# A decoder layer on eight cores: three projections turned from plain float32 products into three-pass split products with stationary weights, and the stores put behind the last load

## The edit

`wo`, `xq0/1` and `xo0/1` become split products. Their 12 ring slots are split in 24 chunks of 128x1024 (ScalarE high, VectorE low), with four buffers for high parts in place of two from `wo0` on. The moving side holds the high and low parts of the 72 token columns (74 with the scale and offset) side by side. For each block of 128 output columns and each block of 128 rows there are two matmuls: high weights with both parts (144 or 148 columns), and low weights with the high part (72 or 74). The two halves of a result are added when it is read. `wo` has the weights stationary, so its result is no longer turned. The mixer's and attention's transposed results and h times scale are split by ScalarE and VectorE. Weights of the three are laid out by quads of row blocks. The seven stores of states, keys and values move from between the weight loads to behind the last. Some tiles get other places, and a few steps of the plan move.

```diff
@@ -66,7 +66,7 @@
 
 ITEMS = [(f"k{h}", 4) for h in range(HEADS)] + [(f"v{h}", 4) for h in range(HEADS)] + [("q", 4)] \
     + [("glu_gate", 4), ("glu", 4), ("og", 4), ("ga", 8), ("gb", 8)] \
-    + [(f"mk{i}", 4) for i in range(4)] + [("mv0", 4), ("branch_conv", 4), ("branch_delta", 4), ("mv1", 4), ("wo", 8)] \
+    + [(f"mk{i}", 4) for i in range(4)] + [("mv0", 4), ("branch_conv", 4), ("branch_delta", 4), ("mv1", 4), ("wo0", 4), ("wo1", 4)] \
     + [("mv2", 4), ("xq0", 4), ("xq1", 4), ("mv3", 4), ("xo0", 4), ("xo1", 4), ("ff1_0", 4), ("ff1_1", 4)] \
     + [(f"ffr{q}", 8) for q in range(1, QUARTERS)]
 ORDER = [name for name, _ in ITEMS]
@@ -102,21 +103,33 @@
 
 
 CHUNKS_OF = {name: [i] for i, name in enumerate(WINDOWS)}
-CHUNKS_OF |= {name: [len(WINDOWS) + 2 * i, len(WINDOWS) + 2 * i + 1] for i, name in enumerate(MEMORY)}
-
+_n = len(WINDOWS)
+for _name in ORDER:
+    if _name in MEMORY or _name in SPLIT:
+        CHUNKS_OF[_name] = list(range(_n, _n + (2 if _name in MEMORY else 4)))
+        _n += len(CHUNKS_OF[_name])
+DENSE = _n
+GROWN_HI = CHUNKS_OF["wo0"][0]
+HI_PARTS = 4
+assert GROWN_HI % HI_PARTS == 0
+
+
+LAST_SLICE = {_c: (_name, 2 * _j + 1 if _name in MEMORY else _j)
+              for _name, _chunks in CHUNKS_OF.items() if _name not in WINDOWS for _j, _c in enumerate(_chunks)}
 SPLIT_AT = {}
 for _name, _chunks in CHUNKS_OF.items():
     for _j, _c in enumerate(_chunks):
         if _name in WINDOWS:
             if _c >= 2:
                 SPLIT_AT.setdefault((WINDOWS[_c - 2], 3), []).append(_c)
-        else:
+        elif _c < GROWN_HI:
             _prev = ORDER[ITEM[_name] - 1]
             _at = (_prev, 1 if _j == 0 else 3) if _prev in MEMORY else (_prev, SLICES[_prev] - 2)
             SPLIT_AT.setdefault(_at, []).append(_c)
-
-
-DENSE = 2 * len(MEMORY) + len(WINDOWS)
+        else:
+            SPLIT_AT.setdefault(LAST_SLICE[_c - {0: 2, 1: 2, 2: 3, 3: 3}.get(_c - GROWN_HI, HI_PARTS)], []).append(_c)
+
+
 FF_SLOT0 = FIRST_SLOT["ffr1"]
 SPLIT_AT |= {("ff1_0", 0): [DENSE], ("ff1_0", 3): [DENSE + 1], ("ff1_1", 3): [DENSE + 2]}
 LEAD = 3
@@ -151,10 +164,9 @@
     return sum(n for _, n in ITEMS[:ITEM[name] + 1]) - sum(x for x in PLAN if isinstance(x, int))
 
 
-PLAN += [upto("mv1") - 1, ("mixt", 0, 2), 1]
-PLAN += [upto("wo") + 1, ("wot", 0, 2)]
+PLAN += [upto("mv1") - 2, ("mixt", 0, 2), 2]
 PLAN += [upto("xq0") - 2, ("lnst", 0, 1)]
-PLAN += [upto("xq0") + 2, ("sc", 0, 1)]
+PLAN += [upto("xq0") + 3, ("sc", 0, 1)]
 PLAN += [upto("xq1") + 2, ("sc", 1, GROUPS), ("pt", 0, 1), 1, ("pt", 1, GROUPS), 1, ("av", 0, GROUPS), ("aot", 0, GROUPS)]
 PLAN += [upto("ff1_0") - 2, ("lnst", 1, 2)]
 PLAN += [upto("ffr1"), ("resid", 0, 1), ("ff2", 0, 1), ("hidt", 0, 2), ("ff2", 1, 2), 8, ("ff2", 2, 3), ("hidt", 2, 4), ("ff2", 3, 4), 8,
@@ -212,7 +224,7 @@
     places = [("ring", 8 * i) for i in range(RING)] + [("kth", 0), ("vf", 0), ("ktail", 0), ("vb", 0)]
     ring = [at(f"ring{i}", reg, [P, SLOT], kib) for i, (reg, kib) in enumerate(places)]
     ring_lo = [parts(f"ring_lo{i}", reg, [P, SLOT], kib) for i, (reg, kib) in enumerate(places)]
-    w_hi = [parts(f"w_hi{i}", "whi", [P, KB * P], 4 * i) for i in range(2)]
+    w_hi = [parts(f"w_hi{i}", "whi", [P, KB * P], 4 * i) for i in range(2)] + [parts(f"w_hi{i}", "x", [P, KB * P], 16 + 4 * i) for i in (2, 3)]
     x, x_hi = at("x", "x", [P, KB, WINDOW]), parts("x_hi", "x", [P, KB, 2 * SPAN], 17)
 
     x_lo = [parts(f"x_lo{i}", "mem", [P, 2, 2 * SPAN], i * 16 * SPAN / 1024)[:] for i in range(3)]
@@ -339,6 +353,19 @@
     def blocks_of(name, a, b):
         return unit(name)[0].rearrange("p (i t) -> p i t", t=P)[:, :, a:b]
 
+    def pairs_of(name, n):
+        b = 2 * (ITEM[name] % 2)
+        return flat[:, 512 * b:512 * b + D_MODEL].rearrange("p (b c) -> p b c", c=512)[:, :, 0:4 * n].rearrange("p b (j c) -> p b j c", j=2)
+
+    def in_pairs(a):
+        return a.rearrange("p (b j) t -> p b j t", b=2)
+
+    def attended(g):
+
+        first, n, cols = (0, X_HEADS, slice(OWN, TOK)) if g == SAMPLES else (4 * g, 2, slice(0, OWN))
+        dst = [aot[:, first:first + 2 * n, i, cols].rearrange("p (h d) t -> p d h t", d=2) for i in range(2)]
+        return dst, bank("aot", g)[:, 0:2 * P].rearrange("p (d h t) -> p d h t", d=2, h=n)[:, :, :, 0:cols.stop - cols.start]
+
     def item_done(name):
 
         if is_window(name) and int(name[1]) % 2 == 0:
@@ -414,12 +446,17 @@
             return slot, ring[BUFFER[slot]][:], ring_lo[BUFFER[slot]][:], ff_hi[(n - DENSE) % FF_PARTS][:]
         name = next(i for i, chunks in CHUNKS_OF.items() if n in chunks)
         slot, half = FIRST_SLOT[name], (n % 2 if n >= len(WINDOWS) else int(name[1]) % 2)
+        high = w_hi[n % 2 if n < GROWN_HI else n % HI_PARTS][:]
+        if name in SPLIT:
+            slot += (n - CHUNKS_OF[name][0]) // 2
+            of = lambda buf: buf.rearrange("p (k c) -> p k c", c=4 * P)
+            return slot, *(of(buf[BUFFER[slot]][:])[:, 2 * half:2 * half + 2] for buf in (ring, ring_lo)), of(high)
 
         def of(buf):
             k = buf.rearrange("p (k c) -> p k c", c=2 * P)
             return k[:, 4 * half:4 * half + 4] if name[:2] == "mv" else k[:, :, half * P:(half + 1) * P]
 
-        high = w_hi[n % 2][:].rearrange("p (k c) -> p k c", c=2 * P if name[:2] == "mv" else P)
+        high = high.rearrange("p (k c) -> p k c", c=2 * P if name[:2] == "mv" else P)
         return slot, of(ring[BUFFER[slot]][:]), of(ring_lo[BUFFER[slot]][:]), high
 
 
@@ -543,19 +580,19 @@
             load(cv[:], A["v"], "cache_loaded")
 
         later("glu", memory_tokens)
-        later("wo", caches)
+        later("wo0", caches)
         later("ffr1", params)
-        later("xq0", lambda: store("qlast", qlast[:], (S("qlast_made"), len(WINDOWS)), Q_TAPPED))
-        later("xq0", lambda: store("pconv", u[:, :, OWN:UP], (S("u_ready"), 2)))
-        later("xq0", lambda: store("sconv", u[:, :, UP + DEC_SEQ:U_N]))
-        later("xq0", lambda: store("pdelta", sp[:], (S("state_new"), CHUNKS)))
-        later("xq0", lambda: store("sdelta_out", ss[:], (S("sstate_new"), 1)))
-        later("xq1", lambda: store("mk", mk[:, :, 0:MEM_OWN], emptied("mk3")))
-        later("ff1_0", lambda: store("mv", mv[0:MEM_OWN, 0], emptied("mv3"), emptied("mv2")))
         for s in range(RING, SLOTS):
             for f in late.get(s, ()):
                 f()
             load_w(s)
+        store("pdelta", sp[:], (S("state_new"), CHUNKS))
+        store("sdelta_out", ss[:], (S("sstate_new"), 1))
+        store("mk", mk[:, :, 0:MEM_OWN], emptied("mk3"))
+        store("mv", mv[0:MEM_OWN, 0], emptied("mv3"), emptied("mv2"))
+        store("pconv", u[:, :, OWN:UP], (S("u_ready"), 2))
+        store("sconv", u[:, :, UP + DEC_SEQ:U_N])
+        store("qlast", qlast[:], (S("qlast_made"), len(WINDOWS)), Q_TAPPED)
         for i, cols in enumerate(HALVES):
             sp_q.wait_ge(S("y_done"), i + 1)
             sp_q.dma_start(A["y"][:, cols], y[:, cols]).then_inc(S("stored"), 16)
@@ -737,6 +775,23 @@
                     ins = T.matmul(out[:, j * P:j * P + n], lhsT=w[:, kb], rhs=rhs(kb), start=(kb == 0), stop=(kb == KB - 1))
                 if j % 2:
                     ins.then_inc(S("slot_used"), 1)
+                yield
+
+        def split_blocks(name, rhs, n, ready):
+
+            out = unit(name)
+            for i, chunk in enumerate(CHUNKS_OF[name]):
+                _, _, low, high = split_chunk(chunk)
+                pe.wait_ge(*low_made(chunk))
+                for kb in (2 * i, 2 * i + 1):
+                    ready(kb)
+                    both, hi = rhs(kb)[:].rearrange("p s t -> p (s t)"), rhs(kb)[:, 0]
+                    for j in range(4):
+                        o = out[j // 2][:, (j % 2) * 2 * n:(j % 2 + 1) * 2 * n]
+                        cols = slice(j * P, (j + 1) * P)
+                        T.matmul(o, lhsT=high[:, kb % 2, cols], rhs=both, start=(kb == 0 and j % 2 == 0), stop=False)
+                        ins = T.matmul(o[:, 0:n], lhsT=low[:, kb % 2, cols], rhs=hi, start=False, stop=(kb == KB - 1 and j % 2 == 1))
+                ins.then_inc(S("slot_used") if i % 2 else S("first_half"), 1)
                 yield
 
         def own_rows(out, stationary, kb, w, start, stop):
@@ -879,17 +934,17 @@
                 return row_item(name, from_t(zt), range(CT), lambda kb: (pe.wait_ge(*prepared("zt_pad")), pe.wait_ge(S("z_conv"), kb + 1)))
             if name == "branch_delta":
                 return row_item(name, from_t(zt), range(CT, KB), lambda kb: pe.wait_ge(S("z_delta"), 1))
-            if name == "wo":
-                return row_item(name, from_t(mixt), range(KB), lambda kb: [pe.wait_ge(*w) for i in range(2) for w in bank_read("mixt", i)])
+            if name in ("wo0", "wo1"):
+                return split_blocks(name, lambda kb: mixt[:, kb], TOK, lambda kb: pe.wait_ge(S("mixt_lo"), 2))
             if name in ("xq0", "xq1"):
-                return four_blocks(name, lambda kb: hg[:, kb], P, lambda kb: h_ready(0, kb))
```

(130 more changed lines are left out.)

18 lines of the change are left out of this document (7 added, 11 removed).

## What the kernel has to compute

```python
mk, mv = jnp.split(mem_prompt @ w_mem_kv[l], 2, axis=-1)
proj = x @ p['w_in']
...
mixed = jax.nn.sigmoid(g_a) * br_a + jax.nn.sigmoid(g_b) * br_b
h = layer_norm(DEEPNORM_ALPHA * x + mixed @ p['w_o'], p['ln1_g'], p['ln1_b'])
xq = (h @ p['w_xq']).reshape(B, L, X_HEADS, X_HEAD_DIM)
sc = jnp.einsum('blhd,bmhd->bhlm', xq, mem_k.astype(xq.dtype)).astype(jnp.float32) * (X_HEAD_DIM ** -0.5)
pr = jax.nn.softmax(sc, axis=-1).astype(h.dtype)
xo = jnp.einsum('bhlm,bmhd->blhd', pr, mem_v.astype(h.dtype)).reshape(B, L, D_MODEL) @ p['w_xo']
h = layer_norm(DEEPNORM_ALPHA * h + xo, p['ln2_g'], p['ln2_b'])
ff = jnp.square(jax.nn.relu(h @ p['w_ff1'])) @ p['w_ff2']
y = layer_norm(DEEPNORM_ALPHA * h + ff, p['ln3_g'], p['ln3_b'])
```

## The kernel as it stood

| | |
|---|---|
| median of 3 runs | 430.96 us (428.33 to 431.93) |
| the profiled execution | 428.55 us |
| its span, slowest core (4) | 426.5 us |
| spans of all cores | 417.6 to 426.5 us |
| busy, PE / DVE / ACT / POOL | 397.4 / 236.6 / 192.6 / 130.5 us |
| DMA | 88.52 MB, mean 208 GB/s; 4416 of 18081 packets under 512 B |
| chain that ended last | PE 62%, DVE 12%, DMA 12%, ACT 10% |

### One profiled run, no edit

How to read it: one execution, slowest core, us unless ns; L and a number is a source line. 1 busy time by engine, 2 the same in 40 slices (tenths; PEclk the granted TensorE clock), 3 DMA queues, 4 the chain that set the end, 5 groups by cost and what they waited for, 6 DMA issues and landing times.

```text
span 426.5 us, 7463 instructions; the slowest of 8 cores (417.6 to 426.5 us)
## 1 busy us (share of the span) xinstructions
PE 397.4 (93%) x2954; PEld 323.6 (76%) x2954; DVE 236.6 (55%) x409; ACT 192.6 (45%) x326; POOL 130.5 (31%) x136
## 2 busy tenths in 40 slices
PE   5999999898989999999989997999999789999993
PEld 1599999898848879569977555997899567677761
DVE  1466977985583341433561402254115699898964
ACT  2349798375012626112562112242005676786731
POOL 3022421849999993954400100041000000000000
PEclk9799999999999999999999998999999999999998
DMA  6972320945670111461399999993899989999900
GB/s 165 308 239 101 99 100 28 290 178 200 210 277 8 56 44 57 151 221 68 115 287 332 342 216 225 280 346 114 278 291 351 328 312 294 315 326 338 383 3 28
DMA packets 18081, 88.52 MB, mean 208 GB/s; under 512 B 4416, under 2 KB 6720, under 8 KB 8064
## 3 DMA queue, kind: packets, MB, share of 16 engines
q1 hardware_dynamic: 18048, 88.05, 64.7%
HBM read 86.80 MB, written 1.24 MB: 206 GB/s over the span
## 4 chain that ended last, share of the span: by engine, by line
PE 62%; DVE 12%; DMA 12%; ACT 10%; issue 2%; SPq 0%; DVEq 0%; ACTq 0%
PE bank L782 31%; PE bank L915 14%; DMA ring<-w 9%; PE bank L737 7%; PE bank L745 4%; DMA x<-xT 3%; PE bank L751 2%; DVE ring_lo L1585 2%; DVE values L1611 2%; ACT keys_by_token L1421 1%; DVE inverse_t L1828 1%; ACT w_hi L1337 1%; PE bank L810 1%; ACT ff_hi L1337 1%; ACT a_in L1449 1%
## 5 line engine op out<-in xcount | busy, mean ns | idle before, releaser
L1585 DVE TENSOR_TENSOR ring_lo<-ring,ff_hi 128x2048 fp32r<-128x2048 f32 x28 | 63.7, 2290 | 13.4 <-ACT ff_hi L1337 13.3
L1337 ACT ACTIVATE ff_hi<-ring 128x2048 fp32r<-128x2048 f32 x28 | 53.2, 1913 | 14.7 <-PE bank L782 10.0
L1337 ACT ACTIVATE w_hi<-ring 128x1024 fp32r<-128x1024 f32 x24 | 24.9, 1052 | 56.2 <-DMA ring<-w 27.3
L622 POOL TENSOR_TENSOR ring_lo<-ring,w_hi 128x1024 fp32r<-128x1024 f32 x11 | 26.2, 2384 | 63.1 <-ACT w_hi L1337 63.1
L782 PE MATMUL bank<-x_hi,w_hi 128*128 128x260 f32 x128 | 37.5, 293 | 0.0
L782 PE MATMUL bank<-x_lo,w_hi 128*128 128x260 f32 x128 | 36.4, 284 | 0.0
L782 PE MATMUL bank<-x_hi,ring_lo 128*128 128x260 f32 x128 | 36.4, 284 | 0.0
L1585 DVE TENSOR_TENSOR ring_lo<-ring,w_hi 128x1024 fp32r<-128x1024 f32 x13 | 15.7, 1223 | 32.7 <-ACT w_hi L1337 32.5
L615 POOL TENSOR_TENSOR conv_out<-conv_out,conv_tap 128x408 f32<-128x408 f32 x30 | 32.2, 1075 | 2.4
L737 PE MATMUL bank<-x_own,ring 128*128 128x96 f32 (+1 forms) x256 | 30.2, 274 | 0.0
L737 PE MATMUL bank<-h_times_g,ring 128*128 128x128 f32 x256 | 29.8, 276 | 0.1
(11 more groups left out here) (332 smaller groups left out, 901.3 us busy)
## 6 DMA issues: line engine op xcount, KB each, us to landing
ring<-w SPq DMA_DIRECT2D x75, 1024.0 KB, 10.1
x<-xT SPq DMA_DIRECT2D x4, 544.0 KB, 11.3
ring<-w SPq DMA_DIRECT2D x2, 512.0 KB, 9.5
mem<-memT SPq DMA_DIRECT2D x1, 1024.0 KB, 10.8
cache_k<-kT SPq DMA_DIRECT2D x1, 1024.0 KB, 23.3
cache_v<-v SPq DMA_DIRECT2D x1, 1024.0 KB, 25.3
consts<-cst SPq DMA_DIRECT2D x1, 540.0 KB, 8.8
g<-g SPq DMA_DIRECT2D x1, 288.0 KB
```

The source lines that it names most:

```text
L622: G.tensor_tensor(low, w, high.bitcast(f32), sub).then_inc(low_made(n)[0], 1)
L1337: A_(high, w, ACT.Copy).then_inc(S("w_hi"), 1)
L1585: TT(low, w, high.bitcast(f32), sub).then_inc(low_made(n)[0], 1)
```

## Measured

New time over old: 1.0439, so slower.

The changed kernel takes 449.4 us (median of 4 runs: 448.12, 449.15, 449.65 and 502.13) against 430.7 before: a ratio of 1.0439 with a 95% interval of 1.0382 to 1.0496. The changed kernel is 18.7 us slower where 3.5 us less were forecast. Spans of the eight cores are 437.1 to 447.6 us, where they were 417.6 to 426.5.

The account below looks back on a forecast made before the run. TensorE was taken to bound the kernel first, with transfers pacing the waits soon after. 7 us back, 2.5 us more matmul and 1 us for new steps gave 3.5 us less: 427 us, between 419 and 443.

Parts of the forecast that it names:

- The price of a split pair: Three products: 144 and 72 columns each cost about as much as 256 (120 ns), about 15 us per weight.
- the 2.5 forecast: Mixer output: from 12.1 us, plus 0.7 for six turned blocks, to 15, some 2.5 us more.
- The clock: Three split products: matmul times of about 15 us per weight, with no term for a lower clock.
- The sum: Whole kernel: 7 us back, 2.5 us more matmul, 1 us for new steps, so 3.5 us less.
- The way to the other side: Split matmuls under 256 columns need four passes; 192 pairs add 23 us, about 450 us; slower by over 1%: 0.24.
- 1 us for new steps: Between the products: queries split after the residual and two banks added, 1 us more.
- Transfers: Stores behind the last load: feed-forward weights 8 us earlier or more, returning TensorE idle time, 7 us in all.

## Review

### Why the prediction was wrong

**The main cause.** The mixer output ran at half clock on seven of eight cores: 64 pairs of matmuls of 144 and 72 columns took 25.1 to 25.6 us there, and 15.0 on the one core that kept 2.4 GHz, so some 10 us of the 18.7. The stage behind it, where the clock came back, took 7.0 to 8.5 us on the seven cores and 5.9 on the one. The fall came of a wait of TensorE of about 0.7 us with thin matmuls around it. That the wait was needed is shown: with it taken out and the same thin matmuls (447.94 us) the mixer output took 14.1 to 14.2 us on every core. That the thin matmuls were needed too is well supported, but not settled. With a wait left in and 256 columns moved in all three products (446.2 us) it took 15.5 to 17.5 us and never stood at 0.5; that wait was 0.4 to 0.5 us, though. The attention output had its wait of 0.7 us in both forms: thin, it fell to half clock on two of sixteen cores in two kernels (one being the change itself), and with 256 columns on none of sixteen. That too speaks for the columns, but two falls are few. Once down, 23 to 25 us of thin matmuls never brought the clock back, though TensorE was busy without a break. It came back 2.4 to 5.7 us into the memory values, whose matmuls move 256 columns, and after the attention output within 4 us of plain float32 matmuls of 128 columns. Taking the wait out and moving 256 columns in the attention output, where the same happened on two cores of eight as soon as the first was mended, brought the kernel to 435.67 us.

A longer wait needs no thin matmuls. After 2.2 us of idle the clock fell for about 3.4 us on one core of the kernel before, and after 2.8 to 3.2 us of idle before the scores it fell for 3 to 7 us on all eight cores of the kernel that moves 256 columns.

What the Trainium skill says in "TensorE: Matmul & The Clock Gate", section "HAM oscillation — how this bites in real kernels", is that a product with few rows (M of 128), whose pieces are shorter than the waits of 3 to 5 us for data between them, loses its clock at each wait and starts the next piece cold, and that such a product should be kept free of waits or padded. The runs agree in kind, and cures of both sorts worked here; but the wait was 0.7 us, it stood inside a product of full 128x128 weights and few moving columns, and the clock then stayed down for 25 us of unbroken work.

**The price of a split pair: right.** It was estimated from the kernel before that a matmul of 144 or 72 columns costs as much as one of 256, about 15 us for 64 pairs, as loading the weights sets the pace. At full clock 64 pairs take 14.1 us without a wait, 220 ns each, and moving 256 columns raises that only to 14.8. So the mixer output costs 2.9 us more than its 11.2 before even at full clock (its own turning of six blocks, counted as 0.7, goes, and the stage behind it falls from 6.8 to 5.9 where the clock holds). That leaves 2.0 us more, near the 2.5 forecast, and the attention output stays at 14.2 us, as forecast.

**The clock: the step that failed.** The sum took durations at full clock, about 15 us for the mixer output, and never asked what clock the new matmuls would be granted; seven cores had half of it and took 25. The profile before had a sign: from 262 to 290 us, after 2.2 us of idle, the clock averaged 0.94. There a product of 256 columns brought it back in 3.4 us. Nothing in the trace before showed thin split matmuls, so the fall itself couldn't be read from it (plain float32 matmuls of 96 columns kept the full clock on all eight cores behind a wait of 0.6 us), but a case for it belonged in the sum and in the range.

**The way to the other side: the right number for the wrong reason.** About 450 us was named, on the ground that a matmul under 256 columns needs four passes and a pair 360 ns. It takes 220 ns at full clock and 427 at half clock, start to start.

**1 us for new steps: too small.** The sum gave 1 us to new steps between the products. From the first query matmul to the attention output the kernel after takes 38.4 us instead of 31.0. TensorE waits 2.1 us for the queries before the scores, and that wait was gone when the 24 splits were left out (442.64 us). Behind it the clock stood at 0.5 once more, for 7 to 10 us, which costs some 3.4 to 5 us by my estimate (half of that time). Another 1.8 us (8 pairs) of the first part comes from the plan, which puts the scores one slice of query matmuls later. The part behind them has that slice less and yet takes 3.5 us more, through the half clock and a wait of 0.8 us for the memory values. VectorE had looked free on average, 11.94 of 28 us busy, but its splits stand in one queue with the steps that the next product waits for. Here is that queue in the kernel after, core 3:

```profile
296.58 4.53 DVE L1638 TENSOR_TENSOR ring_lo<-ring,w_hi 128x1024 fp32r<-128x1024 f32 x2 [0.42 <-ACT w_hi L1400]
301.03 1.11 DVE L1715 TENSOR_TENSOR small<-small 128x8 f32<-128x8 f32 x1
302.18 0.89 DVE L1718 SCALAR_TENSOR_TENSOR xq_t<-ln_rows,small,bank 128x72 f32<-128x72 f32 x4
303.11 0.45 DVE L1720 TENSOR_TENSOR xq_t<-xq_t,bank 128x288 f32<-128x288 f32 x1
303.59 0.46 DVE L1726 TENSOR_TENSOR xq_t<-xq_t,ln_rows 128x288 f32<-128x288 f32 x1
304.08 0.46 DVE L1727 SCALAR_TENSOR_TENSOR xq_t<-small,xq_t 128x288 f32<-128x288 f32 x1
...
311.74 0.16 DVE L1715 TENSOR_TENSOR small<-small 128x8 f32<-128x8 f32 x1
```

The two subtractions of the first row took 4.53 us together while GpSimd worked on the first norm (296.3 to 303.4 us), against 1.23 us each at other times, and L1715 took 1.11 us against 0.16 at 311.74. At the short durations the queries would be ready some 3 us earlier by my estimate, more than the 2.1 us that TensorE waited. So GpSimd's work beside VectorE may have as much part in this wait as the queue; no run separates them.

**Transfers: right mechanism, too large.** 7 us were counted back from TensorE's idle time. The stores moved alone, in the kernel before, saved 3.2 us (427.43 us). The loads did come earlier, but the idle time that waited for them was on some cores only: three of eight had none to give back between the attention output and the feed-forward part. And cores 4 to 7 lost 2 to 3 us in the feed-forward part, 84.3 to 85.1 us against 82.3 to 82.4 on cores 0 to 3, as they stood at a granted clock of 0.81 for part of it.

### What to carry to other kernels

Price a matmul with few moving columns twice, at the clock it had and at half of it, and ask for each run of them whether anything waits inside or just before it; the metric takes the worst of eight cores, so a fall on one is enough. Before pairing thin matmuls with a chain of splits, give the first chunks buffers that are free early, or let the matmul move columns that nobody reads when the weight load sets the pace anyway. A queue's average busy share says nothing of what stands in it ahead of the step that is waited for.

### What the runs showed that was not expected

- Moving 256 columns in place of 144 and 72 costs 0.7 us in 14.1 over 64 pairs, yet the mixer output beside a wait kept clear of half clock with them on all eight cores and fell without them on seven.
- A third level of the granted clock: 0.81. It came with full matmuls, on cores 4 to 7 together with 256 columns, on all eight cores with plain float32 of 144 columns, on cores 4 to 7 in the feed-forward part when the stores moved alone, and in none of the thin mixer outputs. With only the mixer output's wait taken out, cores 4 to 7 had it for 4 to 5 us about the start of the thin queries, right behind matmuls of 256 columns. It makes 64 pairs take 17.5 us where 15.6 are taken at 1.0. What the Trainium skill calls the peak-current limiter ("TensorE: Matmul & The Clock Gate", section "Seeing it yourself") is a clock of 13/16 for a whole die once three of its cores run dense matmuls. The level seen here agrees (13/16 is 0.81), and so does its coming on cores 4 to 7 together; but with 256 columns cores 0 and 1 had it and cores 2 and 3 of the same die stood at 1.00, so here it wasn't always the whole die.
- Whether a core falls isn't settled by the program: the changed kernel, with the same 0.7 us wait on every core, kept its clock on one core of eight in the mixer output; in the attention output it kept it on all eight, and, with the mixer output's wait taken out, on six of eight. What decides it on a core stays open.
- Beside GpSimd's work on the first norm VectorE's steps took longer: 4.53 us for two low-part subtractions instead of 2.46, and 1.11 us instead of 0.16 for one of 128x8.
